# Weights cast once to a bf16 copy in memory and streamed from it, in a hybrid attention and SSM layer

## The diff under test

Fifty pieces of weights, all that one tile needs, are copied at the start of the SSM stage from float32 in memory to a bf16 copy in memory (`wcast`), through GpSimd's queue; a piece there is 128 rows of 2048 elements, in the order in which the main stage reads it. In the main stage SyncE's queue loads the pieces from `wcast` for all four tiles, into eight slots of 4 KB per partition instead of four of 8 KB, so a group of weights covers half as many columns (256 instead of 512) or half as many rows. x, y, and the key and value windows go through GpSimd's queue in the main stage, and the copies of the windows to the outputs go through it late in the SSM stage. The C products go from GpSimd to VectorE, into the order of its norms.

```diff
+        wcast = nc.dram_tensor("wcast", [50, 128, 2048], BF16).ap()
...
+        def w_parts(key):
+
+            what, ti = key[0], key[1]
+            if what == "g1":
+                return [(0, 8, 256, w_in[:, 1280 + key[2] * 256:1280 + key[2] * 256 + 256])]
...
+            return [(0, nfd(key[3]), 512, w_fd[key[3] * 512:key[3] * 512 + nfd(key[3]) * 128, key[2] * 512:key[2] * 512 + 512])]
...
         def ssm_pool(e):
...
-            for q in range(4):
...
-                step(C1, c_r, lp[0], ALU.mult)
-                step(C2, c_in, lp[1], ALU.mult)
...
-                step(CPR, C1, C2, ALU.add)
-                step(C1, c_r, lp[2], ALU.mult)
-                step(C2, c_in, lp[0], ALU.mult)
-                mark.cq[q] = step(CPN, C1, C2, ALU.add)
...
+            for key in wkeys[0:50]:
+                for k0, nk, ncols, src in w_parts(key):
+                    e.dma_start(out=w_view(wcast[wslot[key][1]], k0, nk, ncols), in_=src.rearrange("(k p) c -> p k c", p=128)).then_inc(S["cast_" + key[0]], 16)
+                    count["cast_" + key[0]] += 16
+
             ps_full(e, ("V", 0, 3))
             e.memset(US, 0.0).then_inc(S["us0"], 1)
             ps_full(e, ("u", SMP))
+            e.dma_start(out=kws_o[:, 0:127, :], in_=kwin[:, 1:128, :]).then_inc(S["win_out"], 16)
+            e.dma_start(out=vws_o[:, 0:127, :], in_=vwin[:, 1:128, :]).then_inc(S["win_out"], 16)
             e.dma_start(out=wglu_t, in_=w_glu.rearrange("(k p) c -> p k c", p=128)).then_inc(S["wglu_in"], 16)
...
+            def c_part(q):
...
+                tt(C1, c_r, lp[0], ALU.mult, "cparts"); tt(C2, c_in, lp[1], ALU.mult, "cparts")
+                if q:
+                    ps_full(e, ("k", q - 1))
+                    e.wait_ge(S["wd"], 2 * q)
+                tt(CPR, C1, C2, ALU.add, "cparts")
+                tt(C1, c_r, lp[2], ALU.mult, "cparts"); tt(C2, c_in, lp[0], ALU.mult, "cparts")
+                mark.cq[q] = tt(CPN, C1, C2, ALU.add, "cparts")
...
             b_part(3)
+            c_part(0)
             norm(11); norm(12); norm(13)
             phasors()
+            c_part(1)
...
-            norm(18); norm(19); norm(20); norm(21)
+            norm(18); norm(19)
+            c_part(2)
+            norm(20); norm(21)
             scan_unit(0, 0)
             norm(22); norm(23)
             scan_unit(0, 1)
-            norm(24); norm(25)
+            norm(24)
+            c_part(3)
+            norm(25)
...
-        WR = [carve([128, 4096], BF16) for _ in range(4)]
+        WR = [carve([128, 2048], BF16) for _ in range(8)]
...
         def main_sp(e):
...
+            for n, key in enumerate(wkeys):
+                if n < 50:
+                    e.wait_ge(S["cast_" + key[0]], count["cast_" + key[0]])
+                if n >= 8:
+                    name, val = wfree[wkeys[n - 8]]
+                    e.wait_ge(S[name], val)
+                rows = nfd(key[3]) * 512 if key[0] == "fd" else 2048
+                e.dma_start(out=WR[n % 8][:, 0:rows], in_=wcast[n % 50][:, 0:rows]).then_inc(S["w_in%d" % (n % 8)], 16)
...
+        def main_pool(e):
+            e.dma_start(out=wqk[:, :, 0:512], in_=w_in[:, 0:512].rearrange("(k p) c -> p k c", p=128)).then_inc(S["wqk_in"], 16)
+            e.dma_start(out=wqk[:, :, 512:768], in_=w_in[:, 512:768].rearrange("(k p) c -> p k c", p=128)).then_inc(S["wqk_in"], 16)
 
             def x_load(key):
...
-        def main_pool(e):
-            def load(key, parts):
-                slot, n = wslot[key]
-                if n >= 4:
-                    name, val = wfree[wkeys[n - 4]]
-                    e.wait_ge(S[name], val)
-                for dst, src in parts:
-                    e.dma_start(out=dst, in_=src).then_inc(S["w_in%d" % slot], 16)
...
             def M(ti):
-                for dg in range(2):
...
+                for dg in range(4):
```

More of the change, by code:

```diff
@@ L152, in carve, with nfd, wtake, w_view @@
             return v
+        def nfd(g):
+            return 4 if g < 5 else 2
+        wslot = {}
+        wparts = {}
+        wfree = {}
+        def wtake(key):
+            n = len(wslot)
+            wslot[key] = (n % 8, n)
+            wparts[key] = 16 * (n // 8 + 1)
+        for ti in range(4):
+            for dg in range(4):
+                wtake(("g1", ti, dg)); wtake(("g2", ti, dg)); wtake(("b", ti, dg))
+            for hf in range(2):
+                wtake(("o", ti, hf, 0)); wtake(("o", ti, hf, 1))
+            for fg in range(11):
+                wtake(("fg", ti, fg)); wtake(("fu", ti, fg))
+            for hf in range(2):
+                for g in range(6):
+                    wtake(("fd", ti, hf, g))
+        wkeys = list(wslot)
+        assert wslot["g1", 1, 0][1] == 50
+        def w_parts(key):
+            what, ti = key[0], key[1]
+            if what == "g1":
+                return [(0, 8, 256, w_in[:, 1280 + key[2] * 256:1280 + key[2] * 256 + 256])]
+            if what == "g2":
+                return [(0, 8, 256, w_in[:, 2304 + key[2] * 256:2304 + key[2] * 256 + 256])]
+            if what == "b":
+                return [(0, 4, 256, w_ba[:, key[2] * 256:key[2] * 256 + 256]), (4, 4, 256, w_bs[:, key[2] * 256:key[2] * 256 + 256])]
+            if what == "o":
+                return [(0, 4, 512, w_out[key[3] * 512:key[3] * 512 + 512, key[2] * 512:key[2] * 512 + 512])]
+            if what == "fg":
+                return [(0, 8, 256, w_fg[:, key[2] * 256:key[2] * 256 + 256])]
+            if what == "fu":
+                return [(0, 8, 256, w_fu[:, key[2] * 256:key[2] * 256 + 256])]
+            return [(0, nfd(key[3]), 512, w_fd[key[3] * 512:key[3] * 512 + nfd(key[3]) * 128, key[2] * 512:key[2] * 512 + 512])]
+        def w_view(slot, k0, nk, ncols):
+            return slot[:, k0 * ncols:(k0 + nk) * ncols].rearrange("p (k c) -> p k c", c=ncols)
         WB = carve([128, 16, 2, 2, 128], BF16)
@@ L233, in build @@
         apos["o"] = end_ssm
-        sem("param_in", "const_in", "late_in", "wu_in", "wkv_in", "wglu_in", "h0_in", "x_in0", "x_in1", "x_in2",
-            "disc", "disc_act", "powers", "cparts", "bparts", "bdiag", "phasor", "wb", "wd", "kd_copy", "kd_out", "tt_in",
+        sem("param_in", "const_in", "late_in", "wu_in", "wkv_in", "wglu_in", *["cast_" + x for x in ("g1", "g2", "b", "o", "fg", "fu", "fd")], "win_out", "h0_in", "x_in0", "x_in1", "x_in2",
+            "disc", "disc_act", "powers", "cparts", "bparts", "bdiag", "phasor", "wb", "wd", "kd_zero", "kd_copy", "kd_out", "tt_in",
             "sq", "rms", "rinv", "xn", "xT", "u", "uTp", "uTo", "carry", "rot", "scan", "hp", "gelu", "zb", "zf", "sig", "ssmT",
@@ L352, in ssm_sp @@
             e.dma_start(out=h0i, in_=sim_l).then_inc(S["h0_in"], 16)
+            e.wait_ge(S["kd_zero"], 1)
             e.wait_ge(S["kd_copy"], 4)
@@ L374, in ssm_pool @@
             e.dma_start(out=wkv, in_=w_in[:, 512:768].rearrange("(k p) c -> p k c", p=128)).then_inc(S["wkv_in"], 16)
-            e.memset(KD[:, :, 0:7, :], 0.0).then_inc(S["cparts"], 1)
-            up("cparts")
-            e.wait_ge(S["powers"], mark.powers)
-            for q in range(4):
[L380 to L387, removed]
-                step(C1, c_r, lp[0], ALU.mult)
-                step(C2, c_in, lp[1], ALU.mult)
-                if q:
-                    ps_full(e, ("k", q - 1))
-                    e.wait_ge(S["wd"], 2 * q)
-                step(CPR, C1, C2, ALU.add)
-                step(C1, c_r, lp[2], ALU.mult)
-                step(C2, c_in, lp[0], ALU.mult)
-                mark.cq[q] = step(CPN, C1, C2, ALU.add)
-            e.wait_ge(S["cparts"], count["cparts"])
+            e.memset(KD[:, :, 0:7, :], 0.0).then_inc(S["kd_zero"], 1)
+            for key in wkeys[0:50]:
+                for k0, nk, ncols, src in w_parts(key):
+                    e.dma_start(out=w_view(wcast[wslot[key][1]], k0, nk, ncols), in_=src.rearrange("(k p) c -> p k c", p=128)).then_inc(S["cast_" + key[0]], 16)
+                    count["cast_" + key[0]] += 16
             ps_full(e, ("V", 0, 3))
@@ L536, in b_part @@
                 mark.bq[q] = tt(BPI, B1, B2, ALU.add, "bparts")
+            def c_part(q):
+                e.wait_ge(S["powers"], mark.powers)
+                lp = [v[:, :, 4 * q:4 * q + 4].rearrange("p l m -> p m l").unsqueeze(3).broadcast_to([128, 4, 17, 16]) for v in (LPR, LPI, LPN)]
+                c_r = crel[:, 4 * q:4 * q + 4, :].unsqueeze(2).broadcast_to([128, 4, 17, 16])
+                c_in = ciml[:, 4 * q:4 * q + 4, :].unsqueeze(2).broadcast_to([128, 4, 17, 16])
+                tt(C1, c_r, lp[0], ALU.mult, "cparts"); tt(C2, c_in, lp[1], ALU.mult, "cparts")
[5 more added lines that the diff above has]
+                mark.cq[q] = tt(CPN, C1, C2, ALU.add, "cparts")
             def phasors():
@@ L1096, in build @@
         PTss = PTs.rearrange("p o h k -> p (o h) k")
-        sem("xa_in0", "xa_in1", "xa_in2", "xa_in3", "x1_in", "w_in0", "w_in1", "w_in2", "w_in3", "const2_in", "wqk_in",
```

(101 more changed lines are left out.)

## What the kernel has to compute

```python
h = rms_norm(x, norm1_g)
proj = h @ w_in                      # q 512 | k 128 | v 128 | u 512 | gates 2 x 1024
attn_out = sliding_window_attention(rope(q), rope(k), v, sinks)      # window 128
# S5 branch: 32 groups of 16 channels, each with a 64-dim complex diagonal state
h_t = lam_bar * h_(t-1) + B_bar u_t;  y = Re(C h) + d * u
z = gelu(y);  ssm_out = z * sigmoid(z @ w_glu + b_glu)
merged = (sigmoid(gates[..., :D_MODEL]) * (attn_out @ w_branch_attn)
          + sigmoid(gates[..., D_MODEL:]) * (ssm_out @ w_branch_ssm))
x = x + merged @ w_out
h2 = rms_norm(x, norm2_g)
x = x + (silu(h2 @ w_ffn_gate) * (h2 @ w_ffn_up)) @ w_ffn_down
y = rms_norm(x, norm_f_g)
```

## Where the time went without the edit

| | us |
|---|---|
| median of 3 runs | 1627.68 |
| lowest, highest | 1619.07, 1694.76 |
| the profiled execution's own time | 1626.75 |
| its span on the slowest core | 1624.8 |
| TensorE matmuls busy | 1054.2 (65%) |
| VectorE busy | 767.0 (47%) |
| ScalarE busy | 516.3 (32%) |
| GpSimd busy | 168.4 (10%) |

### Profiler output for the unedited kernel

The page is one execution under the profiler, slowest core; times in us unless marked ns, Lnnn a source line. Parts: engine busy times, 40 slices in busy tenths (PEclk is TensorE's granted clock), DMA queues, the critical chain, the costliest instruction groups (busy, mean ns, idle before and its releaser), DMA issues.

```text
span 1624.8 us, 20391 instructions; the slowest of 8 cores (1583.9 to 1624.8 us)
## 1 busy us (share of the span) xinstructions
PE 1054.2 (65%) x6422; PEld 561.0 (35%) x6422; DVE 767.0 (47%) x1327; ACT 516.3 (32%) x1014; POOL 168.4 (10%) x153
## 2 busy tenths in 40 slices
PE   0354244637142357888946789975588898678986
PEld 0132122324121223444412344432244344537842
DVE  3855654396234424466422357542336554224434
ACT  2245343615234332434022344213134322223201
POOL 0404230100200000010100101110000011010110
PEclk9977676867675579999968999997789998888998
DMA  6121121430793055377995747796664789756992
GB/s 124 52 78 40 52 62 58 82 39 8 152 171 87 1 78 78 53 109 97 160 215 81 108 67 111 109 163 163 94 106 74 112 116 183 132 86 97 131 135 62
DMA packets 136391, 159.46 MB, mean 98 GB/s; under 512 B 9824, under 2 KB 125440, under 8 KB 136256
## 3 DMA queue, kind: packets, MB, share of 16 engines
q0 software_dynamic: 115152, 107.49, 46.2%
q1 hardware_dynamic: 21136, 50.67, 11.7%
HBM read 256.36 MB, written 11.34 MB: 165 GB/s over the span
## 4 chain that ended last, share of the span: by engine, by line
PE 37%; DMA 14%; DVE 11%; ACT 6%; issue 5%; SPq 1%; DVEq 1%; POOL 0%; ACTq 0%; POOLq 0%
PE ps L1872 10%; PE ps L1892 9%; PE ps L1837 9%; DMA arena<-w_bs 4%; PE ps L1849 4%; DMA arena<-xo 3%; DMA arena<-w_out 3%; DVE arena L1403 2%; PE vv L1777 2%; DVE arena L1400 2%; ACT arena L1645 2%; DMA y<-arena 1%; DVE arena L1414 1%; DVE arena L1495 1%; DVE arena L1358 1%
## 5 line engine op out<-in xcount | busy, mean ns | idle before, releaser
L1872 PE MATMUL ps<-arena 128*128 128x512 bf16 (+1 forms) x1760 | 328.5, 348 | 2.6 <-ACT arena L1694 1.0
L1837 PE MATMUL ps<-arena 128*128 128x512 bf16 (+1 forms) x800 | 167.4, 370 | 115.8 <-DMA arena<-w_bs 89.3
L1872 PEld LDWEIGHTS ps<-arena 128*128 128x128 bf16 x1760 | 173.9, 100 | 143.5 <-issue 24.4
L1892 PE MATMUL ps<-arena 128*128 128x512 bf16 (+1 forms) x748 | 166.0, 384 | 5.0 <-DMA arena<-w_fd 5.0
L1837 PEld LDWEIGHTS ps<-arena 128*128 128x128 bf16 x800 | 83.4, 105 | 194.5 <-issue 143.4
L871 PE MATMUL ps<-identb,arena 128*128 128x128 bf16 (+1 forms) x272 | 28.0, 265 | 181.1 <-DVE arena L463 171.9
L1525 DVE SCALAR_TENSOR_TENSOR arena<-ps,arena 128x512 f32<-128x512 f32 (+1 forms) x102 | 70.4, 691 | 98.6 <-PE ps L1892 98.6
L1455 DVE SCALAR_TENSOR_TENSOR arena<-arena,ps 128x512 f32<-128x512 f32 (+1 forms) x40 | 23.4, 584 | 195.2 <-PE ps L1837 104.7
L1708 ACT ACTIVATE arena<-ps 128x512 f32<-128x512 f32 (+1 forms) x110 | 56.1, 510 | 160.3 <-PE ps L1872 156.3
L1892 PEld LDWEIGHTS ps<-arena 128*128 128x128 bf16 (+1 forms) x748 | 72.5, 98 | 97.7 <-issue 13.6
L1495 DVE SCALAR_TENSOR_TENSOR arena<-arena,ps 128x512 f32<-128x512 f32 (+1 forms) x110 | 64.0, 582 | 88.9 <-ACT arena L1708 86.2
(11 more groups left out here) (223 smaller groups left out, 1431.6 us busy)
## 6 DMA issues: line engine op xcount, KB each, us to landing
arena<-xo SPq DMA_DIRECT2D x48, 512.0 KB, 8.3
arena<-w_fg POOLq DMA_DIRECT2D x20, 1024.0 KB, 10.1
arena<-w_fu POOLq DMA_DIRECT2D x20, 1024.0 KB, 13.9
arena<-w_in POOLq DMA_DIRECT2D x18, 1024.0 KB, 15.0
arena<-w_fd POOLq DMA_DIRECT2D x16, 1024.0 KB, 14.3
arena<-xp SPq DMA_DIRECT2D x17, 512.0 KB, 4.0
arena<-w_out POOLq DMA_DIRECT2D x8, 1024.0 KB, 14.7
y<-arena SPq DMA_DIRECT2D x16, 512.0 KB, 9.0
```

What stands on the lines that cost most here:

```text
L1837: ins = e.matmul(ps[:, 0:n], lhsT=w[:, kc, dc], rhs=x[:, kc, c0:c0 + n], start=(kc == 0), stop=(kc == nk - 1))
L1872: ins = e.matmul(ps[:, 0:n], lhsT=w[:, kc, ff * 128:(ff + 1) * 128], rhs=h2T[:, kc, lc:lc + n], start=(kc == 0), stop=(kc == 7))
L1892: ins = e.matmul(ps[0:rows, :], lhsT=hT[:, fgp * 8 + kc, j * 128:j * 128 + rows], rhs=wd[:, kc, :], start=(kc == 0), stop=(kc == nk - 1))
```

## Forecast, written ahead of the run

TensorE was taken to bound the stretch after the SSM, idling there for weights. The terms -121 - 25 + 25 + 20 + 10 = -91 us gave 1536 us, range 1460 to 1620 us.

## Timing with the edit

The edit saved 4.8% of the run time.

| | before | after |
|---|---|---|
| median, us | 1644.6 (4 runs, 1619.07 to 1694.76) | 1543.54 (4 runs, 1539.68 to 1553.46) |
| profiled execution, us | 1626.75 | 1546.05 |
| its span, us | 1624.8 | 1544.2 |
| first matmul of M, us | 565.6 | 594.4 |
| from there to the end of the span, us | 1059.2 | 949.8 |

The ratio is 0.9518, with a 95% interval of 0.9427 to 0.9608. The last two rows split it on the slowest core of each profile: the main stage from the first M on is 109.4 us shorter, and what stands before it is 28.8 us longer. In the mean of the eight cores the two are 95.5 us and 28.8 us, since the cores of the kernel before lie further apart.

A forecast was written before the change was run, and what follows sets the result against it.

The forecast's parts named there:

- Weights, -121 us: After the SSM: TensorE's waits for w_bs (89.3 us) and w_out (32.1 us), 121 us, nearly all go.
- The clock, -25 us: Stretches after the SSM where TensorE waits: matmuls at granted clock 0.95 instead of 0.80 save about 25 us.
- C products on VectorE, +25 us: SSM stage: 24 products moved to VectorE, whose norms pace TensorE, add 34 us of work, charged as 25 us.
- The cast beside the SSM, +20 us: SSM stage: the cast fills 16 DMA engines for 277 us, just fits, but slows loads of x: 20 us.
- x and wqk through GpSimd's queue at the start of the main stage, +10 us: Start of the main stage: loads of wqk and x through GpSimd's queue cost 10 us.
- The strongest rival: SSM's end and main stage: cast runs to about 550 us, holds them some 130 us, about 1650 us; slower: 0.12.

## Review

### Why the prediction was right, and which of its terms were not

The forecast was a faster kernel, 1536 us in a range of 1460 to 1620 us; the median measured is 1543.54 us, with a ratio of 0.9518. The main cause is the one forecast: TensorE no longer waits for weights in M and O. Those waits came to 121.4 us (89.3 us for the branch weights before the gate products, 32.1 us for w_out) and are all gone, and from the first matmul of M to the end the span went from 1059.2 to 949.8 us, 109.4 us less. The stages ahead of it became 28.8 us longer. The sum of the forecast was -91 us, that of the two spans is -80.6 us; but of the five terms only the first had its size. The main stage gave 37 us less than the 146 us forecast, and what stands before it cost 26 us less than the 55 us forecast, so that the sum came so near was in part luck.

- *Weights, -121 us.* Right in mechanism, and the waits vanish whole. There are two causes in it, of which the forecast named one, the quick load. With the bf16 copy but the four 8 KB slots of before, 44.0 us of waits stayed; on the slowest core the main stage took 992.4 us, so that the copy is worth 57 to 67 us of it (against two measurements of the main stage without it) and the half-size slots 43 us. In the mean of the eight cores it is 54 to 61 us and 34 us. With big slots, one of the four is free while the three of a group are read, and the next group's other two loads start only when that group ends; eight half-size slots hold a group's three and leave five for what comes next. A load of 1 MB fell from 14.3 us (w_fd) to 6.3 us, which made that wait shorter, not absent.
- *The clock, -25 us.* Too large, and worked out wrongly. It priced the lower granted clock by scaling the matmuls' busy time with it, but the matmuls of one M were busy for 44.0 us at a mean clock of 0.81 and for 41.9 us at 1.00, where the scaling would give 8 us. In the windows of the first three M, TensorE was busy for 140.8 us before and 130.6 us after, 10 us less in all. In the second and third M the clock was 0.78 and 0.74 and is now 0.81: TensorE still idles there.
- *What the forecast did not have: a second chain under the wait.* M's wait for ScalarE's gates grew from 26.4 to 57.9 us. ScalarE squares the next tile's x between the gates, in order, and that x was loaded behind the store of y of the tile before (11.2 us for the store and 12.6 us for the load in the second M). Before, this chain ran partly beside the wait for weights: in the second M TensorE waited 26.3 us for weights and 12.3 us for the gates, and after the change 27.3 us for the gates alone. With the same x loaded one tile earlier, and nothing else changed, the wait falls from 57.9 to 4.9 us, the second and third M take 42.7 us in place of 71.4 and 71.5 us, and the kernel takes 1483 to 1485 us. That is 55 to 59 us (by the ratios and by the times) that the change had left in the kernel, and it is where the rest of the expected 146 us went: 109 us came.
- *C products on VectorE, +25 us.* Wrong in sign. Moved alone, they made the kernel faster: ratio 0.9912 (0.9882 to 0.9941), and the SSM stage ended 11.6 us earlier on the slowest core (404.0 against 415.6 us) and 7.0 us earlier in the mean of the eight. The price of one was right (1.38 us, 33 us in all), but the forecast charged only what VectorE takes on, not what it is freed from: beside GpSimd's products six of its own operations took 12.13 us, and without them 3.06 us. VectorE was busy for 248.1 us of the first 415 us before, and for 242.8 us with the products in it.
- *The cast beside the SSM, +20 us.* Right in mechanism, half the size. With only one of the 50 pieces cast, the first M started at 555.5 us in place of 594.4 us, so the cast costs 38.9 us. Its length was forecast well (277 us of all engines; their share is 1.05 to 1.07 in each of the first three 100 us), but a stage whose own loads need those engines does not get them free: xp landed in 12.2 us in place of 4.0 us, and ScalarE, which squares x in order among its other work, waited 41.7 us for x in place of 1.5 us. The Trainium skill says in "DMA: Bandwidth & Descriptors", section "Queues, rings and completion order", that each DMA engine takes turns between the queues that have work, packet by packet. The trace fits this: a load of xp on SyncE's queue took 12.2 us while pieces of w_in queued on GpSimd's took a median of 57.9 us to land, so it did not wait for all that was queued before it. How finely the engines take turns no run shows.
- *x and wqk through GpSimd's queue at the start of the main stage, +10 us.* Nothing of it reaches the first M: from the main stage's first issue on that queue to the first M it takes 150.0 us before (415.6 to 565.6 us) and 151.2 us after (443.2 to 594.4 us). The first transpose of x is 16.5 us later after that issue (44.1 against 27.6 us); 7.8 us of it come back in the wait for the sample's value window (12.8 us before, 5.0 us after). What gives back the rest was not tried.

The strongest rival, that the cast runs into the main stage and gives 1650 us, did not come: the DMA share falls to 0.38 at 310 to 330 us, and the main stage begins at 443 us. Its premise, packets at near twice the price, did not hold either: over the whole span a packet of the software queue took 108 ns (25.9% of 16 engines' span over 59472 packets), against 104 ns before.

### What to carry to other kernels

When a wait is taken away, ask what else arrives at the same place at nearly the same time: here a store, a load and an in-order square stood right behind the weights, and loading the x of two tiles one tile earlier took 3.4% of the first kernel's time off, beside the 4.8% of the whole change. Weights that are read several times can be converted once and streamed; the number of slots that are free while a group is in use counts beside the speed of a load. Before work is moved between VectorE and GpSimd, compare VectorE's own rows with and without GpSimd busy: what it is freed from belongs in the sum.

### What the runs showed of the hardware that was not expected

- GpSimd's elementwise products slow VectorE's operations that run beside them: 12.13 us against 3.06 us for six of 128x256, 2.78 us against 0.69 us for one of 128x512, 2.89 us against 1.28 us for a norm of 128x1024. The Trainium skill states in "GPSIMD Engine Reference", section "1. Specifications", that the two share their SBUF interfaces, with contention for VectorE's instructions with two inputs there. The trace agrees, and the factor of up to four is this case's. The slowed operations took 2.0 to 2.9 us each, whatever their own length, and a GpSimd product 2.4 us, as if each had stood behind one product; so the shortest lose most.
- A copy in memory that fills the DMA engines triples the landing time of the loads beside it, 4.0 to 12.2 us for 512 KB, and yet they are not held behind it: the copy's own pieces took 55 to 95 us by kind.
- At a mean granted clock of 0.81 over M the matmuls were busy for 44.0 us, at 1.00 for 41.9 us. Here the low mean clock of a stretch with idle time in it was no measure of what the clock cost the matmuls.
